# The last output tile of a two-block transformer kernel in pieces of 256, 128 and 128 tokens, with its stores on two queues

### What does this kernel compute?

```
def swiglu(u, w_gate, w_up, w_down):
    return (jax.nn.silu(u @ w_gate) * (u @ w_up)) @ w_down

h = h + 0.5 * swiglu(rmsnorm_2(h, ffn2_norm[l]), ffn2_w_gate[l], ffn2_w_up[l], ffn2_w_down[l])
y = rmsnorm_2(h, final_norm)        # over the 1024 features of each token
return y[:, N_META:]                # the 512 tokens, float32
```

### What was edited?

The last output tile is made in three pieces of 256, 128 and 128 tokens (`LAST_COLS`). Each piece has its 66 matmuls, its add and square, its sum of squares and its logarithm and exponential. The sums by the matrix of ones for piece a-1 stand between the first and second weight block of piece a; for the last piece the running sum stands there too. Pieces 1 and 2 are multiplied on VectorE in three parts of 4, 3 and 1 tiles in place of four. The first piece is stored in four parts and the second in two, on SyncE's queue; of the third, tiles 0 to 3 go on SyncE's queue and tiles 4 to 7 on ScalarE's. The table of exponentials is loaded ahead of ScalarE's work on the tiles 0 to 6 of the last stage, and the split of the last padding block stands behind the last exponential.

```
+LAST_COLS = [(0, 256), (256, 384), (384, T)]
+OUT_PARTS = [[(0, 2), (2, 4), (4, KD - 1), (KD - 1, KD)], [(0, 4), (4, KD - 1), (KD - 1, KD)], [(0, 4), (4, KD - 1), (KD - 1, KD)]]
+STORES = [[(0, 2), (2, 4), (4, KD - 1), (KD - 1, KD)], [(0, 4), (4, KD)], [(0, 4), (4, KD)]]
...
 # SyncE
-            for i, (k0, k1) in enumerate(OUT_PARTS):
-                sp.wait_ge(s_y, i + 1)
-                sp.dma_start(out_dram[:, k0:k1, 0:256], h[:, k0:k1, M:M + 256]).then_inc(s_out, 16)
+            for a, (c0, c1) in enumerate(LAST_COLS):
+                for k0, k1 in STORES[a][:1] if a == len(LAST_COLS) - 1 else STORES[a]:
+                    sp.wait_ge(s_y, out_made(a, k1))
+                    sp.dma_start(out_dram[:, k0:k1, c0:c1], h[:, k0:k1, M + c0:M + c1]).then_inc(s_out, 16)
...
 # ScalarE
+                    nc.scalar.preload_act_table_set(LN_EXP)
                     for j in range(KD - 1):
                         w_split(b1 + 3 * j + 3 + RING - 1)
                         act.wait_ge(s_acc, SQUARES_BEFORE_LAST + 2 * j + 1)
                         nc.scalar.activation(h[:, j, TQ], h[:, j, TQ], ACT.Copy, scale=sml("final_gain", j)).then_inc(s_gained, 1)
-                    w_split(BLOCKS_PADDED - 1)
...
-            for a in range(2):
+            act.wait_ge(s_rsd, made["rs"])
+            for a, (c0, c1) in enumerate(LAST_COLS):
                 key = ("norm", 4 + a)
-                if a == 0:
-                    nc.scalar.preload_act_table_set(LN_EXP)
-                    act.wait_ge(s_rsd, made["rs"])
                 wait_result(act, key)
...
+            w_split(BLOCKS_PADDED - 1)
+            a, (c0, c1) = len(LAST_COLS) - 1, LAST_COLS[-1]
+            for k0, k1 in STORES[a][1:]:
+                act.wait_ge(s_y, out_made(a, k1))
+                act.dma_start(out_dram[:, k0:k1, c0:c1], h[:, k0:k1, M + c0:M + c1]).then_inc(s_out, 16)
...
 # VectorE
+                last_down(0)
                 dve.wait_ge(s_gained, KD - 1)
                 out_part(0, 0)
                 out_part(0, 1)
-                down(("down", 2, KD - 1), KD - 1, 256, 256)
-                for a, i in ((0, 2), (0, 3), (1, 0), (1, 1), (1, 2), (1, 3)):
-                    out_part(a, i)
+                last_down(1)
+                out_part(0, 2)
+                out_part(0, 3)
+                for i in range(len(OUT_PARTS[1])):
+                    out_part(1, i)
+                last_down(2)
+                for i in range(len(OUT_PARTS[2])):
+                    out_part(2, i)
...
 # TensorE
+                for a, (c0, c1) in enumerate(LAST_COLS):
+                    final = a == len(LAST_COLS) - 1
+
+                    def beside():
+
+                        part_sum(a - 1, False)
+                        part_sum(a - 1, True)
+                        if final:
+                            part_sum(a, False)
+                    m = down(KD - 1, 0, ("down", i, KD - 1 if final else ("part", a)), [(0, M + c0, M + c1)], final, beside if a else None)
+                    if not final:
+                        m.then_inc(s_res, 1)
+                part_sum(a, True)
```

More of the change, by code:

```diff
@@ L71 @@
 SQUARES_BEFORE_LAST = 1 + KD + 2 * 2 * KD + RET_H * 8
-OUT_PARTS = [(0, 2), (2, 4), (4, KD - 1), (KD - 1, KD)]
+LAST_COLS = [(0, 256), (256, 384), (384, T)]
+OUT_PARTS = [[(0, 2), (2, 4), (4, KD - 1), (KD - 1, KD)], [(0, 4), (4, KD - 1), (KD - 1, KD)], [(0, 4), (4, KD - 1), (KD - 1, KD)]]
+OUT_MADE = [sum(len(parts) for parts in OUT_PARTS[:a]) for a in range(len(OUT_PARTS))]
+STORES = [[(0, 2), (2, 4), (4, KD - 1), (KD - 1, KD)], [(0, 4), (4, KD)], [(0, 4), (4, KD)]]
 def results():
@@ L192, in results @@
     ffn_results(add, 2)
-    add(("norm", 5))
+    add(("norm", 6))
     return r
@@ L204, in ffn_results @@
         if (i, d) == (2, KD - 1):
-            add(("down", i, "first half"))
-            add(("norm", 4))
+            for a in range(len(LAST_COLS) - 1):
+                add(("down", i, ("part", a)))
+                add(("norm", 4 + a))
         add(("down", i, d), 3)
@@ L740, in build, with out_made @@
         rs0, squares0 = dsz[:, 0, :], [dqk[:, k, :] for k in range(KD)]
+        def out_made(a, k):
+            return OUT_MADE[a] + sum(k1 <= k for _, k1 in OUT_PARTS[a])
         def halves(ap):
@@ L1318, in _ @@
             ffn(2, M)
-            for a in range(2):
+            act.wait_ge(s_rsd, made["rs"])
+            for a, (c0, c1) in enumerate(LAST_COLS):
                 key = ("norm", 4 + a)
-                if a == 0:
-                    nc.scalar.preload_act_table_set(LN_EXP)
-                    act.wait_ge(s_rsd, made["rs"])
                 wait_result(act, key)
-                half = rs[0][:, a * 256:a * 256 + 256]
-                A.sig(nc.scalar.activation(half, slot(key)[:, 0:256], ACT.Ln, bias=eps[:, 0:1], scale=1.0 / D), *evac_at(key))
+                part = rs[0][:, c0:c1]
+                A.sig(nc.scalar.activation(part, slot(key)[:, 0:c1 - c0], ACT.Ln, bias=eps[:, 0:1], scale=1.0 / D), *evac_at(key))
                 A.sync()
[L1328 to L1332, removed]
+                A.sig(nc.scalar.activation(part, part, ACT.Exp, scale=-0.5), s_rs, made["rs"] + a + 1)
+            w_split(BLOCKS_PADDED - 1)
[3 more added lines that the diff above has]
+                act.dma_start(out_dram[:, k0:k1, c0:c1], h[:, k0:k1, M + c0:M + c1]).then_inc(s_out, 16)
+            act.wait_ge(s_out, 16 * sum(len(stores) for stores in STORES))
         @block.vector
@@ L1807, in out_part, with last_down @@
                     else:
[L1808 to L1810 removed]
+                        ins = nc.vector.tensor_tensor(part, part, norm.unsqueeze(1).broadcast_to([P, k1 - k0, c1 - c0]), ALU.mult)
+                    V.sig(ins, s_y, out_made(a, k1))
+                def last_down(a):
+                    c0, c1 = LAST_COLS[a]
+                    down(("down", 2, KD - 1 if a == len(LAST_COLS) - 1 else ("part", a)), KD - 1, c0, c1 - c0)
+                last_down(0)
                 dve.wait_ge(s_gained, KD - 1)
@@ L2380, in ffn, with part_sum @@
                     down(j, 0, ("down", i, j), parts)
-                middle = M + T // 2
-                def half_sum(a, last):
+                def part_sum(a, last):
+                    c0, c1 = LAST_COLS[a]
                     ps = begin(("norm", 4 + a)) if not last else slot(("norm", 4 + a))
                     pe.wait_ge(s_acc, SQUARES_BEFORE_LAST + 2 * (KD - 1) + (a + 1 if last else 0))
-                    m = mm(ps[:, 0:256], K("ones"), square[0 if last else 1][:, a * 256:a * 256 + 256], not last, last)
+                    m = mm(ps[:, 0:c1 - c0], K("ones"), square[0 if last else 1][:, c0:c1], not last, last)
                     if last:
                         m.then_inc(s_res, 1)
[L2391 to L2398, removed]
+                for a, (c0, c1) in enumerate(LAST_COLS):
[9 more added lines that the diff above has]
+                part_sum(a, True)
             def few_rows(out, k, w):
```

7 lines of the change are left out of this document (4 added, 3 removed).

### What did one profiled run look like?

One profiled execution on the slowest core, in us unless ns is written; L12 is line 12 of the kernel. 1 busy time (PEld: TensorE's weight loads), 2 busy tenths in 40 slices (PEclk: granted clock), 3 DMA queues, 4 the chain that ended last, 5 costly groups with the idle time before them and its releaser, 6 DMA issues.

```text
span 2015.9 us, 30212 instructions
## 1 busy us (share of the span) xinstructions
PE 1990.4 (99%) x11374; PEld 1703.8 (85%) x11374; DVE 862.2 (43%) x1495; ACT 738.0 (37%) x1124; POOL 938.5 (47%) x1220
## 2 busy tenths in 40 slices
PE   8999999999999999999999999999999999999998
PEld 6788777899999999789998888888888888888887
DVE  6844676722222224995442243343334452222112
ACT  4643454532222224535444242323333333222222
POOL 5432212555444565553332535454544665554564
PEclk9999999999999999999999999999999999999999
DMA  5211101222222323221111312222222222222232
GB/s 178 94 56 50 43 32 32 84 89 90 93 90 88 103 94 105 74 94 63 63 64 53 124 60 90 76 97 73 89 75 82 94 91 89 103 90 98 94 105 84
DMA packets 49898, 168.68 MB, mean 84 GB/s; under 512 B 6416, under 2 KB 8592, under 8 KB 49808
## 3 DMA queue, kind: packets, MB, share of 16 engines
q1 hardware_dynamic: 46336, 161.37, 24.2%
q10 hardware_dynamic: 3472, 6.03, 0.9%
HBM read 165.29 MB, written 2.10 MB: 83 GB/s over the span
## 4 chain that ended last, share of the span: by engine, by line
PE 90%; DVE 7%; issue 1%; ACT 1%; POOL 1%; DMA 0%; DVEq 0%; ACTq 0%; POOLq 0%
PE slot L2076 88%; DVE ix_score L1883 1%; DVE top L1879 1%; DVE ix_score L1900 1%; POOL w_lo L2598 1%; DVE x_lo L1853 0%; PE slot L2522 0%; DVE xt L1845 0%; DVE square L1836 0%; PE slot L2256 0%; PE slot L2221 0%; DMA small<-small_in 0%; ACT mixed_hi L945 0%; PE slot L2520 0%; ACT rs L861 0%
## 5 line engine op out<-in xcount | busy, mean ns | idle before, releaser
L2598 POOL TENSOR_TENSOR w_lo<-w_raw,w_hi 128x256 fp32r<-128x256 f32 x1216 | 938.3, 804 | 1066.7 <-ACT w_hi L824 807.7
L2076 PE MATMUL slot<-x_hi,w_hi 128*128 128x264 f32 (+1 forms) x1864 | 640.9, 344 | 0.9 <-DVE x_lo L1853 0.7
L2076 PE MATMUL slot<-x_hi,w_lo 128*128 128x264 f32 (+1 forms) x1864 | 629.3, 338 | 0.0
L2076 PE MATMUL slot<-x_lo,w_hi 128*128 128x264 f32 (+1 forms) x1864 | 627.7, 337 | 0.0
L2076 PEld LDWEIGHTS slot<-x_hi,w_hi 128*128 128x128 f32 x1864 | 350.7, 188 | 48.3 <-issue 7.6
L2076 PEld LDWEIGHTS slot<-x_hi,w_lo 128*128 128x128 f32 x1864 | 350.8, 188 | 38.1 <-issue 1.4
L2076 PEld LDWEIGHTS slot<-x_lo,w_hi 128*128 128x128 f32 x1864 | 350.0, 188 | 38.9
L824 ACT ACTIVATE w_hi<-w_raw 128x1024 fp32r<-128x1024 f32 x215 | 225.4, 1054 | 314.2 <-PE slot L2076 307.0
L2076 PE MATMUL slot<-f_hi,w_hi 128*128 128x264 f32 (+2 forms) x550 | 173.6, 316 | 0.0
L2076 PE MATMUL slot<-f_hi,w_lo 128*128 128x264 f32 (+2 forms) x550 | 173.3, 315 | 0.0
L2076 PE MATMUL slot<-f_lo,w_hi 128*128 128x264 f32 (+2 forms) x550 | 172.9, 314 | 0.0
(11 more groups left out here) (351 smaller groups left out, 2866.3 us busy)
## 6 DMA issues: line engine op xcount, KB each, us to landing
w_raw<-weights SPq DMA_DIRECT2D x303, 512.0 KB, 3.3
h<-x_t ACTq DMA_DIRECT2D x4, 512.0 KB, 6.3
dec<-decays ACTq DMA_DIRECT2D x4, 264.0 KB, 3.2
const<-consts SPq DMA_DIRECT2D x1, 576.0 KB, 6.4
at_rot<-rotations ACTq DMA_DIRECT2D x1, 528.0 KB, 5.0
ix_rot<-rotations ACTq DMA_DIRECT2D x1, 528.0 KB, 6.2
rt_rot<-rotations ACTq DMA_DIRECT2D x1, 528.0 KB, 3.8
w_raw<-weights SPq DMA_DIRECT2D x2, 256.0 KB, 4.2
```

Source lines behind the costliest of these rows:

```text
L2076: return nc.tensor.matmul(out, lhsT, rhs, start=start, stop=stop)
L2598: nc.gpsimd.tensor_tensor(w_lo[j][:, piece], w_raw[j][:, piece], w_hi[j][:, piece].bitcast(F32), ALU.subtract).then_inc(s_lo, 1)
```

### What were the times without the change?

| | |
|---|---|
| median of the timed executions | 2014.43 us |
| the profiled execution | 2017.65 us |
| its span, first to last instruction | 2015.9 us |
| mean granted TensorE clock | 0.997 |
| TensorE matmul busy | 1990.4 us, 11374 matmuls |
| TensorE weight load busy | 1703.8 us |
| VectorE, ScalarE, GpSimd busy | 862.2, 738.0, 938.5 us |
| read from and written to HBM | 165.29 and 2.10 MB |

### What was predicted before the run?

TensorE was taken as the bound until the last tile is made, then a serial tail; +7.05 matmuls, +0.65 sums and -1.75 tail, taken as +5.9 on 2014.43, gave 2020.3 us, own range 2018.8 to 2022, overall 2016.5 to 2024.0.

### Did it help?

About level: a run takes 0.3% more time than it did.

The changed kernel takes 2022.07 us (median of 8 executions, 2020.07 to 2023.75), where the kernel before, run beside it, takes 2015.85 us (8 executions, 2014.33 to 2018.02). The ratio is 1.003 with a 95% interval of 1.002 to 1.0039: it is slower, by 6.2 us, and the interval reaches from 4.0 to 7.9 us. The profiled execution took 2023.03 us, with a span of 2021.2 us where it was 2015.9, and a clock of 0.998 where it was 0.997.

What follows compares the result with a forecast made beforehand.

Steps and rivals of the forecast that it cites:

- The deciding term: Last tile on TensorE: 132 matmuls of 128 columns at 0.112 us replace 66 of 256 at 0.1172, +7.05 us.
- 144-column rows: Six narrow matmuls elsewhere in the earlier trace, four intervals of 0.1125 us each, taken as nearest price for 128 columns.
- Rivals A and B: TensorE's narrow matmuls: A, step 0.058 us, 2013.2 us, chance 0.09; B, step 0.085 us, 2016.8 us, chance 0.08.
- The sums: Sums of squares on TensorE in the last tile: 0.92 + 1.06 us in place of 1.29, taken as +0.65 us.
- The waits inside the pieces: TensorE waiting for VectorE's squares between pieces of the last tile: no cost, with 1.9 us to spare.
- The tail: Serial work after TensorE's last matmul: 1.75 us shorter than 8.24, by 0.83 + 0.82 + 0.1; range 0.7 to 2.0.
- The moved steps: ScalarE's table load and padding split in new places: the load costs nothing, 1.28 us at most; the split delays no store.
- The padding block: GpSimd's late block behind the last exponential: hidden behind the end of the span, by 0.2 to 0.7 us only.
- Rival C: End of the kernel: 512 B rows and GpSimd's late block leave a 0.3 us tail gain; +7.4, 2021.8 us, chance 0.13.
- a sign of being wrong: One of three: step under 0.09 us, TensorE waiting in front of a sum, or the last instruction hanging on GpSimd.

Runs made afterwards that it cites:

- e3_256_192_64: The changed kernel with the last tile in pieces of 256, 192 and 64 tokens; ratio to the kernel before 1.0042 (1.0026 to 1.0057).
- e5_half_loads: The changed kernel with two of three weight loads in both 128-token pieces cut to 64 columns; ratio to the kernel before 1.001 (0.9999 to 1.002).
- e4_pad_early: The changed kernel with the last padding block split behind the second exponential, not the third; ratio to the kernel before 1.0028 (1.0018 to 1.0038).
- e1_two_halves: The changed kernel without narrow pieces, its last tile in two halves of 256 tokens; ratio to the kernel before 1.0003 (0.9994 to 1.0012).
- e7_halves_best: Two 256-token halves with early table load, early padding block, first half multiplied earlier, last four stores alternating queues; ratio to the kernel before 1.0 (0.9991 to 1.0009).
- e6_four_128: The changed kernel with the last tile in four pieces of 128 tokens; ratio to the kernel before 1.0066 (1.005 to 1.0081).
- e8_272_240: Same as `e7_halves_best` but with pieces of 272 and 240 tokens; ratio to the kernel before 1.0004 (0.9995 to 1.0013).
- e2_384_128: The changed kernel with the last tile in two pieces of 384 and 128 tokens; ratio to the kernel before 1.0012 (1.0003 to 1.0022).

### Why was the prediction right?

**The matmuls.** The deciding term, +7.05 us from the 0.112 us of the 144-column rows, measured 132 x 0.1117 - 7.74 = +7.0. That the load alone sets the step, which had been left open between 0.106 and 0.1125, is shown by `e3_256_192_64` (0.1118 at 192 and at 64) and `e5_half_loads` (half a load, about half the step). Rivals A and B, with steps of 0.058 and 0.085, are out, and so is, for these operands, the Trainium skill's sustained step of 81 ns for such pairs ("TensorE: Matmul & The Clock Gate", "Back-to-back issue gap"); its rule for the load, an estimate of 107 ns, is within 5% of the measured 112.

**The sums.** They were mis-sized: +0.65 us forecast, +0.24 measured. The four 256-column instructions cost 2001.88 - 2000.91 - 0.11 = 0.86 (forecast 0.92), the six of 128 columns 2009.92 - 2009.14 - 0.11 = 0.67 (forecast 1.06). I had priced a plain matmul of 128 columns by the busy time over the count of a group, 0.144. Here the six take 0.64 us to the start of the next matmul, 0.107 each, which is 0.22 of the 0.39 us that this term was too high. The rest is the way back, which I had taken from the 256-column sums as 0.19 and which took 0.03 here (2009.78 to 2009.92, less a step of 0.11). That the busy time of the group was too high because it counts the end of each short burst is my reading; no run parts it. X came 7.2 us later behind the tile's start, not 7.7.

**The waits inside the pieces** cost nothing, as forecast. TensorE's timeline has no gap in front of either sum.

**The tail** was shortened by 1.7 us, and 1.75 was forecast (8.26 to 6.54), but by compensating errors, so this agreement is luck. The way to the first multiplication took 1.98 us in place of 1.82: the sum had 0.49 and not 0.42, and the gaps between the timeline's rows add up to 0.23 and not 0.14, which was the chain's figure, with its slightly longer durations. The multiplications took 1.89 in place of 1.74: the first two were faster (1.08 us to the start of the third, forecast 1.41), and the third was 0.46 slower through GpSimd. The end behind them took 2.67 in place of 2.9, so the gain there was 0.36 and not 0.1: the last store of 256 KB landed 2.3 us after its issue and not 2.5.

The trace of the kernel before had the collision in it already. The 0.79 us for a multiplication of 512 elements is a mean over four. Two of them took 1.72 us together, and GpSimd's padding block ran beside the first of these until 2005.47; the other two took 0.69 and 0.68, the second starting 0.61 behind the first.

```profile
2004.91 1.72 DVE L1808 TENSOR_TENSOR h<-h,rs 128x512 f32<-128x512 f32 x2 [5.31 <-ACT rs L1328]
```

**The moved steps.** The table load cost nothing in its new place, and ScalarE still waited there for TensorE for 75.0 us in 21 waits, where it was 76.4:

```profile
1885.78 1.28 ACT L932 ACT_TABLE_LOAD   x1
...
ACT w_hi L833 <- PE slot L2096: 75.0, 21, 4.8
```

The padding block was forecast as hidden, by 0.2 to 0.7 us. It did end 0.4 us before the last store, but it wasn't free: I had looked at when GpSimd ends, and not at what it does to VectorE. Rival C had a loss through this block, but with the wrong mechanism; `e4_pad_early` sizes it at 0.4 us. I had also named as a sign of being wrong that the last instruction hangs on GpSimd. Read by the chain alone, this sign is there. Read by what ends the span it isn't, since the store landed 0.4 us later, but the margin was as thin as forecast, and in `e3_256_192_64` it was gone.

**The time.** Forecast 2020.3 from a base of 2014.43, measured 2022.07 beside a kernel before of 2015.85. The difference was +5.9 forecast, +6.2 timed and +5.5 in the profiles. In the profiles' terms the miss of 0.4 us is the sums of squares. The measured time lies just over the forecast's own range of 2018.8 to 2022 and nearer to rival C's 2021.8, mostly because the first three executions had a median 1.4 us lower than the eight. The times alone don't decide against C, whose +7.4 is inside the interval of 4.0 to 7.9; the profile does, with a tail that is 1.7 us shorter where C had 0.3.

### What carries over to other kernels?

Splitting the moving side of a matmul repeats every weight load, and in this kernel a load of 128 columns cost 0.112 us whether 64, 128, 192 or 240 columns followed; pieces under about 240 columns pay for columns that they don't stream. A shorter tail was worth 1.7 us here and its price was 7.2, both of which could be read from a few rows of the trace before: the tail from the chain, the price from the step between starts (not durations or busy time) of narrow matmuls elsewhere in the kernel. Padding work on GpSimd is to be kept away from VectorE's last operations even if it ends in time, and a mean over a few operations is to be opened up before it is used as a price: one of the four behind the 0.79 us had the collision in it.

### What did the runs show of the hardware that I had not expected?

**VectorE and GpSimd block each other for a whole operation.** An operation of VectorE with two inputs from SBUF that starts early in one of GpSimd's pieces takes 0.43 to 0.53 us longer, and the addition hardly grows with its size: 0.35 to 0.81 and 0.82 at 128 elements, 0.48 to 0.94 at 256, 0.95 to 1.48 at 768 (`e1_two_halves`). It follows what is left of GpSimd's running piece of about 0.7 us, less some 0.2, and is not a lower rate: at the start of the trace before, one operation of 512 elements (L1386) takes 0.74 us alone, 0.86 when GpSimd's piece ends 0.31 us after its start, and 1.22 when it ends 0.67 after it. GpSimd waits in the same way: of its four pieces in `e1_two_halves`, 3.76 us in all, the second takes 1.43, where they take 2.77 together in `e3_256_192_64`, with VectorE done. The Trainium skill states it so: "SBUF — State Buffer", "Who interferes with whom", has the shared port pair as an exclusive lock held for the instruction. The traces agree, with these numbers.

**Short rows of a store cost rate, but not half of it.** The changed kernel's last two stores have rows of 512 B. In 40 slices of 2017 to 2021.2 us:

```profile
GB/s 0 0 0 0 0 0 0 0 0 0 0 0 180 322 327 317 317 312 322 293 108 0 0 20 215 317 336 322 322 312 317 249 88 0 0 0 0 0 0 0
```

That is about 320 GB/s in the full slices, where rows of 1 KB have a mean of about 355 (the slices of `e7_halves_best` above, and of rows 7). The rows of 256 B in `e3_256_192_64` have about 245, with two stores partly side by side (2016.5 to 2020.9 us):

```profile
GB/s 0 0 0 0 0 0 0 0 0 0 0 0 0 0 0 144 261 237 212 224 277 272 249 247 212 49 0 0 0 0 0 0 0 0 0 0 0 0 0 0
```

**Where the spread of the executions comes from.** Equal code ahead of the last stage reached the tile's first matmul at 1990.68, 1990.51 and, in `e6_four_128`, 1987.53 us. At 400 us that difference of 3 us is already there (the last matmul on `mixed_hi` with `w_hi` starts at 397.1, 397.0 and 393.9). The granted clock of TensorE between 8 and 60 us is 0.93 in the kernel before and 1.00 in `e6_four_128` (us, then busy time of PE, PEld, DVE, ACT, POOL, the clock, DMA share, GB/s):

```profile
8.00:60.00 52.00, 47.10 (x183) 36.15 (x184) 42.35 (x56) 25.64 (x37) 32.58 (x39) 0.93 0.45 153
```

```profile
8.00:60.00 52.00, 47.50 (x199) 36.81 (x200) 45.19 (x60) 26.84 (x39) 34.11 (x40) 1.00 0.45 153
```

A mean below 1.00 says that part of the stretch ran at 1.2 GHz and not at 2.4. The changed kernel has 0.97 there and 0.97 again between 200 and 250 us. All ten profiles fall into three groups by these two stretches:

| profiles | clock at 8 to 60 us | clock at 200 to 250 us | tile's first matmul |
|---|---|---|---|
| before, `e3_256_192_64` | 0.93 | 1.00 | 1990.7 |
| changed, `e1_two_halves`, `e4_pad_early` | 0.97 | 0.97 | 1990.5 to 1991.0 |
| `e5_half_loads`, `e8_272_240` | 0.97 | 1.00 | 1988.8, 1989.0 |
| `e2_384_128`, `e7_halves_best` | 1.00 | 0.97 | 1988.9, 1989.1 |
| `e6_four_128` | 1.00 | 1.00 | 1987.5 |

So each drop of the clock, a mean of 0.97, goes with a start of the tile that is some 1.3 to 1.7 us later: none, one and two drops make 1987.5, 1988.8 to 1989.1 and 1990.5 to 1991.0. The timed executions show the same steps: the 15 of the kernel before beside `e8_272_240` took 2014.3 to 2014.9 us at a mean clock of 0.999, 2016.0 at 0.998, 2017.0 to 2018.1 at 0.997 and 2019.3 at 0.996. No run set the clock by intention, and why it falls in one execution and not in another stays open.
